# Score and logit units in pairs, the shared rows of scale and shift back on VectorE, three idle products on TensorE

## The chip, the cores and the metric

The kernel runs on one core of a Trainium2 chip. The metric is the time of one execution on the device in microseconds (us); lower is better. TensorE (PE in the rows; PEld are its weight loads) multiplies, VectorE (DVE) and ScalarE (ACT) do the elementwise work, GpSimd (POOL) and SyncE (SP) mostly issue transfers. Each engine takes its instructions in order and meets the others through semaphores.

## The reference

One layer of a decoder trunk over 256 tokens of width 1024, all in float32. What the change touches lies in the first half, the mixing sub-layer:

- `mod = silu(c) @ w_ada + b_ada` gives six rows of 1024: shift, scale and gate for each of the two sub-layers. Row sections 0 and 1 (shift and scale of the first norm) are needed before anything else can be projected: `h = rms_norm(x) * (1 + scale) + shift`.
- `z = h @ w_in` is one wide projection, cut into blocks.
- The token indexer: for each of 8 heads `score += iw * relu(iq @ ik.T)`, causal, then the 64 best keys of each query.
- Attention over those keys: 8 heads of `logits = q @ k.T / 8 + bias`, softmax, times v.
- In parallel a gated linear recurrence (HGRN2) runs in eight levels over the sequence; both branches are projected, gated, merged, projected again and added to x.

The second sub-layer routes each token to 4 of 32 experts. All 32 experts' weights (some 400 MB) are streamed from HBM; that is the longer part of the run.

## The kernel before

All weights of the first sub-layer come through a ring of six 1 MB slots (`raw_ring`), loaded by SyncE in one fixed order (`mixer_stream`): tiles `ada` 0 to 7 (the weights of sections 0 and 1), `in` 0, 1, 2, `ada` 8 to 11, `in` 3, and so on. A slot is loaded again when its last reader has signalled: `slot_read` waits on `ada_used` for an `ada` tile and on `z_mm` for an `in` tile. So `in` 3 is issued only after block 1 of the projection (`z_mm` 2).

**Start.** VectorE builds a row sum `acc` for each section: four tiles, two rows of 128x1024 weights each, one `scalar_tensor_tensor` per row (L939; the first row of a section L937), in `ada_tile`. TensorE then adds `acc` up over the partitions and turns it into columns with 8 products of one column each (`ada_columns`, L1565), and signals `ada_mm`. Two rows are an exception (`SHARED_ADA = (6, 7)`): the second row of tiles 6 and 7 isn't added by VectorE, but goes through TensorE, which runs 8 one-column products with the weights themselves for each (L1560) into the same sum of section 1. With both sections there, VectorE makes scale and shift ready (L960, L961), and ScalarE and VectorE write `hT`, which the projection reads.

**Projection.** `z_block(n)` runs 16 products of 128x128 by 128x256 (block 0 at L1621; the others at L1625 and L1636). In the trace each float32 product is two weight loads and two matmul records. Blocks 3 and 7 are cut into parts (`z_open`, `z_part`, L1648): 4 products ahead, and the other 12 dealt out between the units of the indexer and of the attention.

**Units.** A unit u is two products with 64 rows of weights (L1666 scores, L1686 logits): even units use rows 0 to 63, odd ones rows 64 to 127, and write PSUM bank 2 or 3. Units 0 to 3 have 128 columns to a product, units 4 to 7 have 256. After each unit come one or two products of block 3 or 7. A score unit's result is read by ScalarE (relu, L713) and summed by VectorE (L1050); unit u waits for relu u-2. A logit unit's result is read by VectorE itself (L1083); unit u waits for that of u-2.

**After the logits.** VectorE takes the maxima (L1092, L1094), ScalarE runs the exponentials, TensorE runs blocks 8 and 9, transposes the probabilities (L1700) into banks 2 and 3, and ScalarE copies them out (L744). ScalarE's order there is: block 8 out of PSUM, block 9 out of PSUM (L703), then the six copies. VectorE meanwhile has the sums of section 3 and the first levels of the recurrence; TensorE's level products (L1731 for level 0, L1740 for the others) wait for its operands (`lvl_x`).

The order on every engine is written out by hand; there is no planner.

Of the kernel before, what the change touches and what calls it, by code (L numbers as in the profile page):

```python
# [22 lines left out]
P = 128  # L23
# [11 lines left out]
ATT_H, ATT_D = 8, 64  # L35
# [53 lines left out]
def build(nc, x, c, w_ada, b_ada, norm_mix_w, w_in, hgrn_lb_logits, hgrn_norm_w, rel_bias, w_proj_a,  # L89
# [3 lines left out]
    TT, KC = T // P, D // P  # L93
# [15 lines left out]
    with ctx:  # L109
        def sem(name):  # L110
            return ctx.enter_context(nc.semaphore(name))
# [5 lines left out]
        ident = sb("ident", [P, P], F32)  # L117
        iota = sb("iota", [P, NEVER + 1 + SLOTS], F32)
        x_sb = sb("x_sb", [P, TT, D], F32)
# [20 lines left out]
        with mix:  # L140
# [17 lines left out]
            cc = sb("cc", [P, 4, KC], F32, mix)  # L158
# [33 lines left out]
        ps = ctx.enter_context(nc.psum_tensor("ps", [P, 8, 512], F32))  # L192
# [22 lines left out]
        c_exp = sem("c_exp")  # L215
        acc_ready = sem("acc_ready")
        ada_mm = sem("ada_mm")
        ada_rows = sem("ada_rows")
        mod_ready = sem("mod_ready")
        sq_done = sem("sq_done")  # L220
        ln_in = sem("ln_in")
# [12 lines left out]
        brow_ready = sem("brow_ready")  # L234
# [109 lines left out]
        def raw(s):  # L344
            return raw_ring[:, s, :]
# [14 lines left out]
        def tile_at(kind, n):  # L360

            s, full = place[(kind, n)]
            a, w = tile_src(kind, n).shape[1:]
            return raw(s)[:, 0:a * w].rearrange("p (a w) -> p a w", a=a), raw_full[s], full
# [61 lines left out]
            return 4 if n % 2 == 0 else 6  # L426

        BROW_BANKS = (4, 5, 6, 7, 4, 5, 6, 7)
        SHARED_ADA = (6, 7)
        H_ORDER = (0, 2, 1, 3, 4, 6, 5, 7)  # L430

        def z_bank(n):
# [10 lines left out]
        def _(sp):  # L443
            def slot_read(kind, i):

                if kind == "ada":
                    sp.wait_ge(ada_used, i + 1)
                    if i in SHARED_ADA:
                        sp.wait_ge(ada_rows, SHARED_ADA.index(i) + 1)
                elif kind == "in":  # L450
                    sp.wait_ge(z_mm, i + 1)
                elif kind == "out":
                    sp.wait_ge(out_mm, 4 + i + 1)
                else:
                    sp.wait_ge(proj_mm, 2 * i + 2)

            sp.dma_start(x_sb[:, :, :], x[0].rearrange("(t p) d -> p t d", p=P)).then_inc(ld_x, 16)
            for n, (kind, i) in enumerate(stream):
# [3 lines left out]
                dst, full, _ = tile_at(kind, i)  # L462
# [70 lines left out]
            for p, (g, q) in enumerate(END):  # L533
# [7 lines left out]
                for piece in range(len(cuts) - 1):  # L541
                    cols = slice(cuts[piece], cuts[piece + 1])
                    for ab in range(2):
                        s = slot_of(g, q, ab)
# [80 lines left out]
        def _(a):  # L625
# [60 lines left out]
            def evac_z(n, plain=False):  # L686
                a.wait_ge(z_mm, n + 1)
                bank = ps[:, z_bank(n), :]
                kind = Z_BLOCKS[n][0]
                if kind == "IKV":  # L690
                    rows = bank[:, T:T + 144].rearrange("p (t n) -> p t n", t=TT)
                    nc.scalar.activation(z[0:64, Z_IK, 0:T], bank[64:128, 0:T], ACT.Copy)
                    nc.scalar.activation(z[64:128, Z_IK, 0:T], bank[64:128, 0:T], ACT.Copy)
                    nc.scalar.activation(z[:, Z_IK, T:T + 16].rearrange("p (t n) -> p t n", t=TT), rows[:, :, 0:8], ACT.Copy,
                                         scale=ATT_H ** -0.5 * ATT_D ** -0.5).then_inc(ik_ready, 1)
                    nc.scalar.activation(z[0:64, Z_KV, 0:T], bank[0:64, 0:T], ACT.Copy)
                    nc.scalar.activation(z[64:128, Z_KV, 0:T], bank[0:64, 0:T], ACT.Copy)
                    nc.scalar.activation(z[:, Z_KV, T:T + 128].rearrange("p (t n) -> p t n", t=TT), rows[:, :, 8:72],
                                         ACT.Copy).then_inc(z_ready, 1)
                elif kind == "GATE" and not plain:  # L700
                    nc.scalar.activation(z[:, Z_AT[n], :], bank, ACT.Sigmoid).then_inc(z_ready, 1)
                else:
                    nc.scalar.activation(z[:, Z_AT[n], :], bank, ACT.Copy).then_inc(z_ready, 1)  # L703
# [33 lines left out]
                                             bias=small[:, 40 + hd:41 + hd],  # L737
                                             accum_out=small[:, 56 + hd:57 + hd]).then_inc(probs_ready, 1)
            evac_z(8)
            evac_z(9)  # L740
            a.wait_ge(brow_out, 16)
            for u in range(6):
                a.wait_ge(pT_mm, u + 1)
                nc.scalar.activation(pT[:, u // 2, 4 * (u % 2):4 * (u % 2) + 4, :],  # L744
                                     ps[:, 2 + u % 2, :].rearrange("p (h t) -> p h t", h=4),
                                     ACT.Copy).then_inc(pT_ready, 1)
            a.wait_ge(hg_lin, 1)
            nc.scalar.activation(lx1, lx1, ACT.Exp, scale=-1.0).then_inc(hg_exp, 1)
            a.wait_ge(z_ready, 9)
# [156 lines left out]
        def _(v):  # L906
# [18 lines left out]
            def ada_tile(s, n):  # L925

                dst = acc[:, s % 2, :]
                if s >= 2 and n == 0:

                    v.wait_ge(ada_mm, s - 1)  # L930
                w, full, at = tile_at("ada", 4 * s + n)
                v.wait_ge(full, at)
                rows = 1 if 4 * s + n in SHARED_ADA else 2
                for jj in range(rows):
                    j = 2 * n + jj
                    if j == 0:
                        step(V.tensor_scalar(dst, w[:, 0, :], cc[:, 1, 0:1], None, ALU.mult))  # L937
                        continue
                    ins = V.scalar_tensor_tensor(out=dst, in0=w[:, jj, :], scalar=cc[:, 1, j:j + 1], in1=dst,  # L939
                                                 op0=ALU.mult, op1=ALU.add)  # L940
                    if jj < rows - 1:
                        step(ins)
                    else:
                        after(ada_used, 4 * s + n + 1, ins)
                if n == 3:
                    V.tensor_copy(small[:, 66:67], dst[:, 1023:1024]).then_inc(acc_ready, 1)
# [90 lines left out]
            for tt in range(TT):  # L1037
                S = (tt + 1) * P
                for hp in range(4):
                    u = 4 * tt + hp  # L1040
# [33 lines left out]
            for tt in range(TT):  # L1074
                for hp in range(4):
                    u = 4 * tt + hp
                    v.wait_ge(logit_mm, u + 1)
                    n0, w = (0, 1) if tt == 0 else (1, 2)
# [455 lines left out]
        def _(pe):  # L1534
            mm = nc.tensor.matmul
# [15 lines left out]
            def ada_columns(s):  # L1551

                if s == 1:
                    pe.wait_ge(rows_ready, 1)
                    for n in SHARED_ADA:
                        w, full, at = tile_at("ada", n)
                        j = 2 * (n % 4) + 1
                        pe.wait_ge(full, at)
                        for k in range(KC):
                            last = mm(ps[:, 5, k:k + 1], w[:, 1, P * k:P * k + P], cc[:, 1, j:j + 1],  # L1560
                                      start=(n == SHARED_ADA[0] and k == 0), stop=False)
                        last.then_inc(ada_rows, 1)
                pe.wait_ge(acc_ready, s + 1)
                for k in range(KC):
                    last = mm(ps[:, 4 + s, k:k + 1], acc[:, s, P * k:P * k + P], upper[:, 1, 0:1],  # L1565
                              start=(s == 0 and k == 0), stop=(k == KC - 1))
                last.then_inc(ada_mm, 1)

            def transposes(src, bank, tt, sig):
# [26 lines left out]
            for j in range(2):  # L1596
                last = tr(ps[:, 5, 32 + j:56:2], ffn_rows[:, j:256:2], ident[0:12, 0:12])
# [46 lines left out]
            def z_part(n, lo, hi):  # L1644
                w = tile_at("in", n)[0]
                for m in range(lo, hi):
                    j, k = m // KC, m % KC
                    last = mm(ps[:, z_bank(n), T * j:T * j + T], w[:, k, P * j:P * j + P], hT[:, k, :], start=(k == 0), stop=(k == KC - 1))  # L1648
                if hi == 2 * KC:
                    last.then_inc(z_mm, 1)  # L1650
# [8 lines left out]
            for u in range(8):  # L1659
                tt, S = u // 4, (u // 4 + 1) * P  # L1660
                if u >= 2:
                    pe.wait_ge(relu_ready, u - 1)

                r, lo = u % 4, 64 * (u % 2)
                for j in range(2):
                    last = mm(ps[:, 2 + u % 2, j * S:(j + 1) * S],  # L1666
                              z[lo:lo + 64, Z_IQ + r // 2, T * j + tt * P:T * j + tt * P + P],
                              z[lo:lo + 64, Z_IK, 0:S], start=True, stop=True)
                last.then_inc(score_mm, 1)
                z_part(3, 4 + 3 * u // 2, 4 + 3 * (u + 1) // 2)  # L1670
            ada(2)
            for n in range(4, 7):
                z_block(n)
# [5 lines left out]
            for u in range(8):  # L1679
                tt, S = u // 4, (u // 4 + 1) * P  # L1680
                if u >= 2:
                    pe.wait_ge(logit_ready, u - 1)

                r, lo = u % 4, 64 * (u % 2)
                for j in range(2):
                    last = mm(ps[:, 2 + u % 2, j * S:(j + 1) * S],  # L1686
                              z[lo:lo + 64, Z_QB + r // 2, T * j + tt * P:T * j + tt * P + P],
                              z[lo:lo + 64, Z_KV, 0:S], start=True, stop=True)
                last.then_inc(logit_mm, 1)
                z_part(7, 4 + 3 * u // 2, 4 + 3 * (u + 1) // 2)  # L1690
            z_block(8)
            z_block(9)

# [434 lines left out]
```

## Time and profile before

| | before |
|---|---|
| median of 3 runs | 1233.46 us (1232.19 to 1233.62) |
| the profiled execution, its own time | 1233.96 us |
| its span, first to last instruction | 1232.1 us |
| TensorE busy | 1131.0 us (92%) |
| VectorE, ScalarE, GpSimd busy | 392.9, 194.6, 14.4 us |
| from HBM | 463.93 MB, mean 379 GB/s |

The shares are averages over two very different parts: up to about 300 us the first sub-layer, where the transfers pause now and then, and after it the stream of experts at some 430 GB/s. Busy shares don't tell what a change is worth; the place of each wait in the chain does.

### The profile page before, as it was taken

The numbers are of one execution on the slowest core, as the hardware profiler recorded it, in microseconds if no ns is written. First come the engines' busy times: TensorE is split into PE (matmuls) and PEld (weight loads), VectorE is DVE, ScalarE is ACT, GpSimd is POOL, SyncE is SP. The second block draws the span as 40 slices with busy tenths as digits, with TensorE's granted clock in tenths as the row PEclk, the third lists the DMA queues.
The fourth block names the chain that finished last, engine by engine and source line by source line (L and its number), as shares of the span: only waits on it lengthen the run. The fifth ranks groups of instructions, "written<-read, shape, count | busy, mean of one in ns | idle before, by whom it ended". The sixth has DMA issues, their size and how long they took to land.

```text
span 1232.1 us, 14388 instructions
## 1 busy us (share of the span) xinstructions
PE 1131.0 (92%) x5725; PEld 579.0 (47%) x5725; DVE 392.9 (32%) x830; ACT 194.6 (16%) x417; POOL 14.4 (1%) x27
## 2 busy tenths in 40 slices
PE   7999999999999998989798979898988989897996
PEld 5877899888334242424242433324242424242432
DVE  6466992534513030303030312212130303030424
ACT  3123523102111010102020201101010101020102
POOL 0020000000000000000000000000000000000000
PEclk9999999999999999999999999999999999999999
DMA  9993763776999999999999999999999999999995
GB/s 359 325 312 108 276 205 103 273 307 267 396 410 430 410 430 432 431 429 432 431 429 432 429 431 431 430 432 431 429 432 429 431 432 429 432 430 431 426 418 228
DMA packets 71066, 467.05 MB, mean 379 GB/s; under 512 B 8532, under 2 KB 33416, under 8 KB 45560
## 3 DMA queue, kind: packets, MB, share of 16 engines
q1 hardware_dynamic: 68384, 460.11, 90.5%
q0 software_dynamic: 1616, 6.23, 1.4%
q8 instruction: 24, 0.39, 0.1%
q10 hardware_dynamic: 1032, 0.23, 0.1%
q14 instruction: 10, 0.08, 0.0%
HBM read 463.93 MB, written 2.62 MB: 379 GB/s over the span
## 4 chain that ended last, share of the span: by engine, by line
PE 73%; DMA 24%; DVE 1%; issue 1%; SPq 1%; ACT 0%; DVEq 0%; ACTq 0%
PE ps L1922 22%; DMA raw_b<-in_w_mlp_dram 22%; PE ps L1944 17%; PE ps L1625 7%; PE ps L1902 4%; PE ps L1894 3%; PE ps L1954 3%; PE ps L1787 2%; PE ps L1636 2%; PE ps L1797 2%; DMA raw_ring<-in_w_mlp_dram 2%; PE ps L1648 1%; PE ps L1740 1%; PE ps L1621 1%; DMA raw_ring<-in_w_ada_dram 1%
## 5 line engine op out<-in xcount | busy, mean ns | idle before, releaser
L1922 PE MATMUL ps<-raw_b,xs 128*64 128x512 f32 x1216 | 335.8, 609 | 47.9 <-DMA raw_b<-in_w_mlp_dram 25.1
L1922 PE MATMUL ps<-raw_ring,xs 128*64 128x512 f32 x784 | 248.0, 629 | 29.8 <-DMA raw_ring<-in_w_mlp_dram 29.8
L1922 PEld LDWEIGHTS ps<-raw_b,xs 128*64 128x64 f32 x1216 | 109.9, 140 | 262.5 <-issue 230.9
L1944 PE MATMUL ps<-raw_ring,hidden_work 128*64 128x512 f32 x752 | 219.6, 595 | 1.3 <-DVE hidden_work L1386 0.7
L1402 DVE COPY hs_lin<-ps 128x512 f32<-128x512 f32 x16 | 11.0, 690 | 532.2 <-PE ps L1922 532.2
L1922 PEld LDWEIGHTS ps<-raw_ring,xs 128*64 128x64 f32 x784 | 75.9, 144 | 117.1 <-issue 79.3
L1944 PE MATMUL ps<-raw_b,hidden_work 128*64 128x512 f32 x272 | 113.3, 595 | 0.0
L1944 PEld LDWEIGHTS ps<-raw_ring,hidden_work 128*64 128x64 f32 x752 | 67.4, 137 | 71.7 <-issue 70.1
L1625 PE MATMUL ps<-hT,raw_ring 128*128 128x256 f32 x416 | 91.4, 379 | 0.0
L843 ACT ACTIVATE h<-ps 128x512 f32<-128x512 f32 x16 | 9.6, 597 | 479.6 <-PE ps L1922 479.6
L1625 PEld LDWEIGHTS ps<-hT,raw_ring 128*128 128x128 f32 x416 | 78.6, 190 | 10.9 <-issue 0.5
L1944 PEld LDWEIGHTS ps<-raw_b,hidden_work 128*64 128x64 f32 x272 | 33.9, 137 | 70.7 <-issue 70.2
L1902 PE MATMUL ps<-ysb,st 128*128 128x512 f32 x128 | 58.6, 596 | 0.8 <-DVE ysb L1354 0.8
L939 DVE SCALAR_TENSOR_TENSOR acc<-raw_ring,cc,acc 128x1024 f32<-128x1024 f32 x40 | 51.4, 1285 | 6.9 <-DMA raw_ring<-in_w_ada_dram 5.5
L832 ACT ACTIVATE xs<-ps,ffn_col 128x128 f32<-128x128 f32 x120 | 43.5, 468 | 30.3 <-PE ps L1894 30.3
L1365 DVE TENSOR_TENSOR hidden_work<-ps,b1T 128x256 f32<-128x256 f32 x128 | 45.2, 416 | 7.4 <-PE ps L1954 6.1
L1894 PE MATMUL ps<-pick,h_parts 128*128 128x128 bf16 x720 | 42.8, 219 | 0.0
L1894 PEld LDWEIGHTS ps<-pick,h_parts 128*128 128x128 bf16 x720 | 41.6, 98 | 1.0 <-issue 0.8
L1341 DVE TENSOR_SCALAR pick_g<-iota,route 128x64 f32<-128x64 f32 x64 | 15.7, 309 | 70.5 <-PE ps L1885 70.4
L1349 DVE TENSOR_TENSOR hT<-hT,ps 128x512 f32<-128x512 f32 x56 | 35.1, 680 | 3.0 <-PE ps L1904 2.5
L1902 PEld LDWEIGHTS ps<-ysb,st 128*128 128x128 f32 x128 | 23.0, 191 | 26.3 <-issue 24.7
L1787 PE MATMUL ps<-bias,raw_ring 128*128 128x256 f32 x128 | 28.1, 380 | 0.7 <-issue 0.7
(318 smaller groups left out, 895.3 us busy)
## 6 DMA issues: line engine op xcount, KB each, us to landing
raw_b<-in_w_mlp_dram SPq DMA_DIRECT2D x88, 2048.0 KB, 17.0
raw_ring<-in_w_mlp_dram SPq DMA_DIRECT2D x87, 2048.0 KB, 16.7
raw_ring<-in_w_ada_dram SPq DMA_DIRECT2D x24, 1024.0 KB, 8.3
raw_ring<-in_w_in_dram SPq DMA_DIRECT2D x20, 1024.0 KB, 6.9
raw_ring<-in_w_mlp_dram SPq DMA_DIRECT2D x14, 1024.0 KB, 12.1
raw_b<-in_w_mlp_dram SPq DMA_DIRECT2D x6, 1024.0 KB, 11.9
raw_ring<-in_w_out_dram SPq DMA_DIRECT2D x4, 1024.0 KB, 8.6
extra_tile<-in_w_mlp_dram SPq DMA_DIRECT2D x2, 2048.0 KB, 11.9
```

The source lines that it names most:

```text
L832: last = nc.scalar.activation(xs[:, k, :], ps[:, at + bank, P * (k % 4):P * (k % 4) + P], ACT.Identity, scale=ffn_col[:, 32 + k:33 + k], b ...
L939: ins = V.scalar_tensor_tensor(out=dst, in0=w[:, jj, :], scalar=cc[:, 1, j:j + 1], in1=dst, op0=ALU.mult, op1=ALU.add)
L1349: V.tensor_tensor(dst, dst, ps[:, Y_BANKS[n], :], ALU.add).then_inc(y_added, 1)
L1365: V.tensor_tensor(dst[:, 4 * hf:4 * hf + 4, half_cols(ab)], ps[:, bank + hf, :].rearrange("p (c s) -> p c s", c=4)[:, :, half_cols(ab)], b ...
L1625: last = mm(bank[:, T * j:T * j + T], w[:, k, P * j:P * j + P], hT[:, k, :], start=(k == 0), stop=(k == KC - 1))
L1636: last = mm(bank[:, T * tt:T * tt + T], hT[:, k, tt * P:(tt + 1) * P], w[:, k, :], start=(k == 0), stop=(k == KC - 1))
L1787: last = mm(ps[:, 2 * (u % 2) + bk, T * j:T * j + T], w[:, k, lo:lo + P], src[:, k, :], start=(k == 0), stop=(k == 3))
L1894: last = mm(ps[:, bank + k // 4, P * (k % 4):P * (k % 4) + P], h_parts[:, tt, part, d_cols(k)], pick[:, tt, :], start=(tt == 0 and part == ...
L1902: last = mm(ps[:, Y_BANKS[n], :], st[:, rows], ysb[:, cols], start=True, stop=not bias)
L1922: last = mm(ps[64 * ab:64 * ab + 64, nb, :], xs[:, 2 * i + j, SLOTS * ab:SLOTS * ab + SLOTS], expert_slot(slot_of(g, i, ab))[:, 2 * FF * j ...
L1944: last = mm(ps[64 * ab:64 * ab + 64, 4 + nb, :], act[:, 4 * i + j, SLOTS * ab:SLOTS * ab + SLOTS], expert_slot(slot_of(g, W1_TILES + i, ab ...
L1954: last = tr(ps[:, bank, P * c:P * c + P], hs[:, 512 * hf + c:512 * hf + 512:4], ident[:, :])
```

## The change

It has four parts.

1. The 16 one-column products on the weights of tiles 6 and 7 go, with their semaphore `ada_rows`; VectorE adds those two rows like all others. SyncE no longer waits for `ada_rows`.
2. Ahead of the second sum, TensorE runs three products of the identity with 512 columns of x into bank 7; nobody reads them. They wait until ScalarE has emptied bank 7 (`brow_ready` 8).
3. Score and logit units run in pairs: after units 1, 3 and 5 come four products of block 3 or 7, after the others none. The last part of the block, with its signal `z_mm`, so comes after unit 5, and units 6 and 7 stand behind it.
4. ScalarE takes block 9 out of PSUM after the six copies of the probabilities and not before them.

```diff
-        SHARED_ADA = (6, 7)
...
                 if kind == "ada":
                     sp.wait_ge(ada_used, i + 1)
-                    if i in SHARED_ADA:
-                        sp.wait_ge(ada_rows, SHARED_ADA.index(i) + 1)
...
             evac_z(8)
-            evac_z(9)
             a.wait_ge(brow_out, 16)
             for u in range(6):
                 a.wait_ge(pT_mm, u + 1)
...
                                      ACT.Copy).then_inc(pT_ready, 1)
+            evac_z(9)
             a.wait_ge(hg_lin, 1)
...
-                rows = 1 if 4 * s + n in SHARED_ADA else 2
-                for jj in range(rows):
+                for jj in range(2):
...
-                    if jj < rows - 1:
+                    if jj == 0:
                         step(ins)
...
                 if s == 1:
                     pe.wait_ge(rows_ready, 1)
-                    for n in SHARED_ADA:
-                        w, full, at = tile_at("ada", n)
-                        j = 2 * (n % 4) + 1
-                        pe.wait_ge(full, at)
-                        for k in range(KC):
-                            last = mm(ps[:, 5, k:k + 1], w[:, 1, P * k:P * k + P], cc[:, 1, j:j + 1],
-                                      start=(n == SHARED_ADA[0] and k == 0), stop=False)
-                        last.then_inc(ada_rows, 1)
+                    pe.wait_ge(brow_ready, ATT_H)
+                    for _ in range(3):
+                        mm(ps[:, 7, :], ident[:, :], x_sb[:, 0, 0:512], start=True, stop=True)
                 pe.wait_ge(acc_ready, s + 1)
                 for k in range(KC):
                     last = mm(ps[:, 4 + s, k:k + 1], acc[:, s, P * k:P * k + P], upper[:, 1, 0:1],
-                              start=(s == 0 and k == 0), stop=(k == KC - 1))
+                              start=(k == 0), stop=(k == KC - 1))
...
                 last.then_inc(score_mm, 1)
-                z_part(3, 4 + 3 * u // 2, 4 + 3 * (u + 1) // 2)
+                if u in (1, 3, 5):
+                    z_part(3, 2 * u + 2, 2 * u + 6)
...
                 last.then_inc(logit_mm, 1)
-                z_part(7, 4 + 3 * u // 2, 4 + 3 * (u + 1) // 2)
+                if u in (1, 3, 5):
+                    z_part(7, 2 * u + 2, 2 * u + 6)
```

## Rows read from the trace of the kernel before

**Rows 1.** The page: the chain that ended last, by engine.
```profile
PE 73%; DMA 24%; DVE 1%; issue 1%; SPq 1%; ACT 0%; DVEq 0%; ACTq 0%
```

**Rows 2.** Windows: length, busy (records) of PE, PEld, DVE, ACT, POOL; PEclk, DMA share, GB/s.
```profile
245.00:250.00 5.00, 5.00 (x25) 4.41 (x24) 2.07 (x3) 0.00 (x0) 0.00 (x0) 1.00 0.02 6
...
400.00:1200.00 800.00, 722.25 (x3654) 282.74 (x3650) 165.75 (x382) 91.47 (x200) 0.00 (x0) 0.97 1.01 429
```

**Rows 3.** The chain of waits in order of time: start, length (us), what.
```profile
27.30 6.83 PE ps L1560 x32
34.13 3.43 PE ps L1565 x16
...
38.83 8.72 PE ps L1621 x32
...
61.43 1.78 PE ps L1648 x8
63.21 0.64 PE ps L1666 x4
63.85 0.63 PE ps L1648 x2
...
65.11 1.06 PE ps L1648 x4
...
69.14 1.06 PE ps L1666 x4
...
76.75 1.72 PE ps L1548 x4
...
99.19 1.73 PE ps L1648 x8
...
114.46 6.91 PE ps L1625 x32
...
145.21 1.78 PE ps L1544 x16
```

**Rows 4.** Two lines' weight loads: duration ns least/median/most, first and last start.
```profile
L1560 PEld LDWEIGHTS ps<-cc,raw_ring x32: 333/333/334, 27.1 to 33.7; 128*128 128x128 f32 x32
...
L1625 PEld LDWEIGHTS ps<-hT,raw_ring x416: 190/190/192, 47.2 to 236.9; 128*128 128x128 f32 x139
```

**Rows 5.** Timeline of VectorE, 20 to 32 us: start, us, line, operation, count, idle before.
```profile
21.76 5.25 DVE L939 SCALAR_TENSOR_TENSOR acc<-raw_ring,cc,acc 128x1024 f32<-128x1024 f32 x4
27.95 1.29 DVE L939 SCALAR_TENSOR_TENSOR acc<-raw_ring,cc,acc 128x1024 f32<-128x1024 f32 x1 [0.94 <-DMA raw_ring<-in_w_ada_dram]
```

**Rows 6.** Timeline, 54 to 55 us: SyncE's issue of tile `in` 3.
```profile
54.48 0.37 SPq L469 DMA_DIRECT2D raw_ring<-in_w_in_dram  x1
```

**Rows 7.** DMA issues, 54 to 61 us: count, KB, us from issue to landing.
```profile
raw_ring<-in_w_in_dram SPq DMA_DIRECT2D x1, 1024.0 KB, 5.0
```

**Rows 8.** Windows of PE alone: length, busy (records), PEclk, DMA share, GB/s.
```profile
54.00:56.00 2.00, 2.00 (x11) 1.00 0.72 257
...
424.00:430.00 6.00, 3.31 (x12) 0.81 1.01 434
598.00:606.00 8.00, 5.31 (x26) 1.00 1.00 428
```

**Rows 9.** Who waited for whom, 63 to 115 us: total us, times, longest.
```profile
DVE bias L1083 <- PE ps L1686: 11.6, 8, 4.1
```

**Rows 10.** Timeline, 98 to 152 us: VectorE's last logit unit; ScalarE's block 9.
```profile
113.50 0.88 DVE L1083 SCALAR_TENSOR_TENSOR bias<-ps,bias 128x256 f32<-128x256 f32 x2 [0.80 <-PE ps L1686]
...
128.31 0.60 ACT L703 ACTIVATE z<-ps 128x512 f32<-128x512 f32 x1 [2.31 <-PE ps L1636]
```

**Rows 11.** Windows of VectorE alone: length, busy (instructions), PEclk, DMA share, GB/s.
```profile
114.40:154.60 40.20, 38.05 (x46) 1.00 0.69 242
```

**Rows 12.** Timeline, 153.5 to 155.5 us: VectorE's operands of level 1, TensorE's loads of them.
```profile
153.88 0.69 DVE L1159 TENSOR_TENSOR level_x<-z 128x512 f32<-128x512 f32 x1
...
154.63 0.97 PEld L1740 LDWEIGHTS ps<-level_x 128*128 128x128 f32 x8
```

More of the change, by code:

```diff
@@ L217, in build @@
         ada_mm = sem("ada_mm")
-        ada_rows = sem("ada_rows")
         mod_ready = sem("mod_ready")
```

## The prediction

> **What bounds the kernel now.** I read the page's chain first, then windows, then the chain in order of time, then VectorE's and the transfers' rows at each place that the diff touches. The chain is 73% TensorE and 24% transfers [rows 1]. From 400 to 1200 us the transfers run at share 1.01 and 429 GB/s [rows 2]: that part is as long as its bytes. But the expert stream starts into ring slots that the first sub-layer must give back; at 245 to 250 us, TensorE fully busy, the transfers stand at 0.02 [rows 2]. So a microsecond that TensorE saves before that is passed on to the end, and I cost the change there alone. The profiled execution took 1233.96 us, 0.5 over the median of 1233.46; the sum is made against 1233.96 and I don't shift it.
>
> **Part 1 and 2: the shared rows and the three products.** TensorE loses the 16 one-column products, 6.83 us from 27.30 [rows 3]. VectorE gains two rows of 1.31 us (four take 5.25 [rows 5]). Its first four end at 27.01; tile 6's second row ends at 28.3, which covers the 0.94 us wait for tile 7 [rows 5]; two more rows end at 30.9, the signal is out at about 31.1. That is 1.7 us later than now, and TensorE's idle products lie beside it: a product of 512 columns took 0.86 us (two in 1.72 [rows 3]), three take 2.6 us at that rate and 5.2 us at half of it, so they end between 29.9 and 32.5. The second sum starts between 31.2 and 32.5, not at 34.13. I take 32.0.
>
> What the three products are worth beyond that is the clock. The granted-clock column says 1.00 throughout, but a 128x128 weight load takes 333 ns at 27 to 34 us and 190 ns from 47 us on [rows 4], and eight one-column products take 3.43 us at 34 us but 1.78 us at 145 us [rows 3]: the first is the level of 1.2 GHz, the second 2.4 GHz. Block 0 takes 8.72 us where a later block takes 6.91 [rows 3], so the clock rises inside it, once TensorE has dense 128-row products. One-column products, busy as they look, had not raised it. The three products are such dense work for up to 5.2 us, against the 8.72 us of the block that saw the rise, so I take it that the clock is up when the sum begins. Bounds: up, the eight take 1.78 and block 0 takes 6.91; not up, 3.43 and 8.72.
>
> The step to block 0 stays 1.27 us (37.56 to 38.83), and blocks 1 and 2 take 13.88 us (47.55 to 61.43) [rows 3]. With the clock up: 32.0 + 1.8 + 1.3 + 6.9 + 13.9 = 55.9, 5.5 us before the 61.43 at which block 3 now begins. Without: 32.5 + 3.4 + 1.3 + 8.7 + 13.9 = 59.8, 1.6 us.
>
> What is late next is block 3's tile. It is issued at 54.48, when block 1 ends, and lands 5.0 us later, at 59.5 [rows 6, 7]. Issued 5.5 us earlier it doesn't land 5.5 us earlier, because the transfers ahead of it are queued: only what was idle in 54 to 56, 0.28 of 2 us, can be recovered [rows 8]. So it lands at about 58.9, TensorE waits 3 us for it, and 2.5 us of the 5.5 stay. The two ends for the early part are then 2.5 us with the clock up and 1.6 with it down, nearly one answer. GpSimd's write of the bias rows waits for the last row sum and goes out 1.7 us later; it shares the same full transfer engines, and its reader is needed tens of microseconds on. SyncE's dropped waits came true before it reached them.
>
> A new wait of 3 us can cost the clock. After an idle of 2.69 us (6.00 less 3.31 busy) the mean clock of 424 to 430 was 0.81; after as much idle (8.00 less 5.31) that of 598 to 606 was 1.00 [rows 8]: it happens or not. The stretch at 0.81 is 6 x 0.19 = 1.1 us of clock lost; as its upper end I take the 1.8 us that block 0 loses now. The Trainium skill, "TensorE: Matmul & The Clock Gate" (section "Why this matters for your kernels"), warns against idle gaps between bursts of products for this reason. By that rule the clock falls and the early part is 0.7 us; these two rows disagree with each other, so it is a rival below and not the forecast.
>
> **Part 3: scores in pairs.** In the chain a unit of two 128-column products takes 0.64 us, one of 256 columns 1.06; one product of block 3 between them takes 0.63, two take 1.06 [rows 3]. A product inside a block takes 6.91/16 = 0.43, so each turn between 64-row and 128-row weights costs 0.21 us, on both sides. Now there are 16 turns, and four units of each size with eight pieces (four of 0.63, four of 1.06) are 13.6 us. In pairs there are eight turns, the last into the section's sum that follows (76.75 [rows 3]): 8 x 0.21 = 1.6 us saved, if the turn inside a pair, from rows 0-63 to rows 64-127, is free. No row shows that turn. Bounds: 0.21 us as for the others (0.8 us saved), or the odd unit beside the even one (below). I take free, between the two. The buffers allow pairs: a pair and its four products take 1.06 + 1.92 = 3.0 us and ScalarE and VectorE work on both units meanwhile. The last two units have nothing behind them, so VectorE ends its sums 1 us later against TensorE; it has 4.1 us to spare before the first logits [rows 9].
>
> **Logits in pairs.** TensorE saves the same 1.6 us between 99.19 and 114.46 [rows 3], but here VectorE is next. Its last unit starts 0.17 us after the product and ends at 114.38 [rows 10]. In pairs the products end at 114.46 + 0.0 - 1.83 = 112.63 (the turn into block 8 comes after); unit 6 is there at 111.78, VectorE reads it until 112.85 and unit 7 until 113.74: 0.64 us earlier, not 1.6. From there VectorE is busy 38.05 of 40.20 us until 154.6 [rows 11], the rest being the steps between instructions, and TensorE meets it there: operands of level 1 end at 154.57, TensorE's load starts at 154.63 [rows 12]. So of the logits' gain 0.64 us stays, plus at most 0.1; I take 0.7, and TensorE will stand at level 1 for about 1 us. With a paid turn inside the pairs it is -0.2.
>
> **Part 4: block 9's copy.** ScalarE was idle 2.31 us before it and spends 0.60 on it [rows 10]; the probabilities' copies start up to 0.5 us earlier. Between nothing and 0.5; it lies before level 1, where VectorE decides, so I count nothing. Without that cover it would be a gain.
>
> **Sum.** 2.5 + 1.6 + 0.7 = 4.8 us off 1233.96: 1229.1 us.
>
> **Rivals.**
> *The clock is not up, or falls again.* For it: the 32.5 us end of the idle products is close; a 3 us idle follows. Not up, the early part is 1.6: 1230.0. Up and fallen at the wait, 2.5 - 1.8: 1231.0. Not up, and up later in block 0 than now, nothing is left of the early part beyond 0.2: 1231.4. Against it: the idle products are 128 rows by 512 columns, denser than what stood there.
> *The turn inside a pair is paid.* Scores 0.8, logits -0.2, early 2.5: 3.1, 1230.9. For it: every turn in the rows costs. Against it: the two units use other rows.
> *Even and odd unit run side by side.* Then a pair costs half its products, 2 x 0.43 + 2 x 0.85 = 2.6 us more in the scores and about 1.7 more through VectorE in the logits: 1224.8. Against it: the order is two products of one unit, then two of the other, so at most their edges meet (0.1 or 0.2 us a pair). The Trainium skill, "TensorE: Matmul & The Clock Gate" (section "Part 3: Packing small matmuls — row/col tiling"), says that products with weights in distinct row groups run concurrently; no row here shows it.
> *Slower: the clock stays low through the scores.* If it falls in the wait for block 3, what follows is half 64-row units, and the one-column products show that a busy TensorE alone doesn't raise it: 13.6 us of scores at half rate cost up to 13 more, 1237 to 1239. It decides once more than the 4.8 us of the sum go that way, that is with over 9.6 us at half rate. Against it: four dense products stand in each pair.
> That the change does nothing is excluded: its turns and products are gone from the program.
>
> **How the numbers follow.** Forecast 0.53 (1228.0 to 1230.0 by itself), clock 0.26, paid turn 0.10, side by side 0.07, slower 0.04. A measurement of this kernel can tell 0.2%, about 2.5 us, from no change, so faster means under 1231.0: forecast, side by side, three quarters of the clock cases and half of the paid turns, 0.84; slower 0.04; the rest, 0.12, the same. The range from 1226.3 to 1231.6 leaves out the full side by side and the slow case, and some of the late clocks.
>
> **What would show it.** Weight loads of the second sum at 190 ns and block 0 at 6.9 us; block 3 starting near 58.9 us with TensorE waiting for a transfer; scores 1.6 us shorter; TensorE waiting about 1 us for VectorE at level 1. It is wrong if block 0 is still at half rate, if the rows inside a pair show a load that waits, or if the shift at 300 us is not there at the end.

## The result and the profile after

The changed kernel takes 1225.58 us (median of 5, 1224.85 to 1228.38) against 1233.46 us before: ratio 0.9941, 95% interval 0.9928 to 0.9954. That is 7.9 us, where 4.8 were forecast with a range down to 1226.3. The profiled execution took 1224.96 us with a span of 1223.2.

Lines have moved: the idle products are L1552, section 1's sum L1555 (L1565 before), block 0 L1611 (L1621), block 3 and 7 in parts L1638 (L1648), score units L1656 (L1666), logit units L1677 (L1686), the maxima L1087 (L1092), level 1 L1732 (L1740). The chain of waits of the changed kernel (start, length in us, what), beside [rows 3]:

```profile
27.85 5.33 PE ps L1552 x6
33.18 1.86 PE ps L1555 x16
...
36.31 8.83 PE ps L1611 x32
...
52.08 7.32 DMA raw_ring<-in_w_in_dram
...
59.44 1.99 PE ps L1638 x8
61.44 0.65 PE ps L1656 x8
62.09 1.92 PE ps L1638 x8
...
66.59 1.07 PE ps L1656 x8
...
70.66 1.91 PE ps L1543 x4
72.57 20.72 PE ps L1615 x96
93.29 1.73 PE ps L1638 x8
...
103.16 1.17 PE ps L1677 x8
...
106.16 1.23 DVE small L1087
...
146.29 2.05 PE ps L1732 x16
```

Read it in four steps. Block 3 begins at 59.44, not 61.43: 2.0 us gained. From there to the next whole block it is 13.13 us (72.57 less 59.44), where it was 17.04 (78.47 less 61.43): 3.9 us. From block 7's first product to VectorE's maxima it is 12.87 us (106.16 less 93.29), where it was 15.2 (114.38 less 99.19, [rows 3, 10]): 2.35 us. From the logits' end to level 1 nothing changes, about 40.1 us both times (106.13 to 146.24 against 114.38 to 154.57, [rows 12]). Together 8.3 us at level 1, and the span is 8.9 us shorter. Of the first 2.0 us a part may belong to the execution and not to the change (see the pairs alone, below).

The row that carries the surplus is the pair: two units, eight records, in 0.65 us. One unit alone took 0.64 [rows 3]. The weight loads say the same. First a unit of the kernel before, then a pair of the changed one, timeline (start, us, engine, line, operation, count, idle before):

```profile
63.13 0.52 PEld L1666 LDWEIGHTS ps<-z 64*128 64x128 f32 x4 [0.33 <-issue]
```

```profile
61.37 0.53 PEld L1656 LDWEIGHTS ps<-z 64*128 64x128 f32 x8 [0.33 <-issue]
61.37 0.72 PE L1656 MATMUL ps<-z 64*128 64x128 f32 x8
...
66.52 1.14 PE L1656 MATMUL ps<-z 64*128 64x256 f32 x8
```

Eight loads are busy as long as four were: TensorE works on both units of a pair at once. In the trace their matmul records start by twos, some 13 ns apart.

### The profile page after: what moved, and what is told of

Same layout as the page of the kernel before. It is cut to its first block, busy times and chain, and to the rows that moved or that the text cites. A ratio compares the mean times of both kernels' runs of the same rounds, so it can differ in the third digit from the quotient of the medians.

```text
span 1223.2 us, 14336 instructions
## 1 busy us (share of the span) xinstructions
PE 1118.6 (91%) x5699; PEld 568.9 (47%) x5699; DVE 395.4 (32%) x832; ACT 194.2 (16%) x417; POOL 14.4 (1%) x27
## 4 chain that ended last, share of the span: by engine, by line
PE 69%; DMA 25%; DVE 4%; issue 1%; SPq 1%; ACT 0%; DVEq 0%; ACTq 0%
PE ps L1914 22%; DMA raw_b<-in_w_mlp_dram 22%; PE ps L1936 17%; PE ps L1615 7%; PE ps L1894 4%; PE ps L1886 3%; PE ps L1946 3%; PE ps L1779 2%; PE ps L1789 2%; DMA raw_ring<-in_w_mlp_dram 2%; PE ps L1638 1%; PE ps L1732 1%; DVE acc L934 1%; PE ps L1611 1%; DMA raw_ring<-in_w_ada_dram 1%
## 5 line engine op out<-in xcount | busy, mean ns | idle before, releaser
L934 DVE SCALAR_TENSOR_TENSOR acc<-raw_ring,cc,acc 128x1024 f32<-128x1024 f32 x42 | 54.0, 1285 | 6.4 <-DMA raw_ring<-in_w_ada_dram 4.9
```

## The experiments

**Is it the halves of the rows, or the turns?** Theory A: the two units of a pair run side by side because their weights lie in rows 0 to 63 and 64 to 127. Theory B: a pair is short because it has fewer turns. The test keeps the pairs and gives both units of each the same half; VectorE's readers follow the new order, and the logits are changed alike.

```diff
-                        hd = 4 * (hp // 2) + hp % 2 + 2 * j
+                        r = (0, 2, 1, 3)[hp]
+                        hd = 4 * (r // 2) + r % 2 + 2 * j
...
-                r, lo = u % 4, 64 * (u % 2)
+                r = (0, 2, 1, 3)[u % 4]
+                lo = 64 * (r % 2)
```

> The changed kernel, but the two units of a pair take weights from the same half of the rows (order of the units 0, 2, 1, 3 in place of 0, 1, 2, 3). Theory A, the two units of a pair run side by side because their weights lie in different halves: now they can't, a pair takes 1.06 us (128 columns) or 1.92 us (256) in place of 0.65 and 1.07, the scores grow by 2.6 us and the logits by 1.7 us at VectorE's end; about 1229.9 us. Theory B, the pair is short because it has fewer turns between 64-row and 128-row weights, whatever half: nothing changes, about 1225.6 us.

Measured: 1230.48 us, ratio 0.998 (0.9965 to 0.9994). Its chain:

```profile
59.12 3.68 PE ps L1640 x8
62.80 1.09 PE ps L1659 x8
...
68.82 1.92 PE ps L1659 x8
...
76.50 20.72 PE ps L1617 x96
97.22 1.73 PE ps L1640 x8
...
111.81 1.23 DVE small L1089
```

A pair in one half takes 1.09 and 1.92 us, in two halves 0.65 and 1.07. Theory A stands; B, that the turns are the whole of it, falls. The 1.09 tells one thing more: 0.21 for one turn and 0.88 for four products, so a second unit in the same half follows the first at no cost. (The turn that the forecast called free, from one half to the other, stands alone in no run: there the units overlap.) For pairs that don't overlap the forecast's sizes come out here. The scores take 17.38 us (59.12 to 76.50), of which the first four products, 3.68 in place of 1.78, are 1.90 too many; the rest is 15.5, 1.6 less than before. Block 7 to the maxima takes 14.59, 0.6 less. Those 3.68 us are a fall of the clock, as in the next run. Level 1 begins 5.6 us later than in the changed kernel's trace (151.93 and 146.29): 1.7 of them are the clock's (3.68 against 1.99), 4.3 the halves' (2.6 in the scores, 1.7 in the logits), less 0.3 as block 3 begins sooner.

**Parts 1, 2 and 4 without the pairs.** The units dealt out singly again in the changed kernel:

```diff
-                if u in (1, 3, 5):
-                    z_part(3, 2 * u + 2, 2 * u + 6)
+                z_part(3, 4 + 3 * u // 2, 4 + 3 * (u + 1) // 2)
```

and the same for block 7.

> The changed kernel with the units dealt out singly again, as before the change (part 3 undone). If the pairs carry 6.3 us (3.9 us in the scores, 2.35 us at VectorE's end of the logits), as the two traces say: about 1231.5 us. If the clock and the row sums carried the surplus over the forecast, it stays under 1229 us. Both theories of the pair say the former.

Measured: 1233.66 us, ratio 0.9999 (0.9988 to 1.001), 2.2 us above what the pairs' 6.3 alone would make. The other parts alone give nothing that can be measured; the interval leaves room for 1.5 us. The chain, and a window of TensorE (length, busy, clock, DMA share, GB/s), show why:

```profile
50.90 8.03 DMA raw_ring<-in_w_in_dram
...
58.97 3.68 PE ps L1638 x8
62.65 0.64 PE ps L1656 x4
```

```profile
58.00:66.00 8.00, 7.03 (x26) 0.79 0.91 296
```

Block 3 begins at 58.97, where the forecast had 58.9, and waits for its tile, though 1.13 us and not 3. Its first four products take 3.68 us in place of 1.78: the clock is at 0.79 in the mean of 58 to 66 us, and this eats 1.9 of the 2.5 us. Against the changed kernel's 1.99 it is 1.7 us, most of those 2.2. The first unit starts at 62.65 where it started at 63.21 [rows 3]. The Trainium skill's warning about idle gaps ("TensorE: Matmul & The Clock Gate", section "Why this matters for your kernels") speaks of longer gaps than this 1.13 us; here the measurement decides.

This isn't the single units' doing: TensorE's code up to block 3 is the changed kernel's. Of seven profiled executions with that code, four waited 1.13 to 2.29 us for the tile (this one, the one before, and below part 4 undone and VectorE's two instructions) and took 3.60 to 3.78 us for the four products; the changed kernel and the two halves of the pairs (below) waited 0.42 to 1.06 us and took 1.99. So by the start of the first unit (63.21 before) the early part of the change gives 1.8 to 2.2 us in three executions and 0.4 to 0.6 in four.

**The pairs alone**, in the kernel before:

```diff
-                z_part(3, 4 + 3 * u // 2, 4 + 3 * (u + 1) // 2)
+                if u in (1, 3, 5):
+                    z_part(3, 2 * u + 2, 2 * u + 6)
```

> The kernel before with part 3 alone (units in pairs). If the parts add up: 1233.5 less 6.3, about 1227.2 us, with scores of 13.1 us from block 3's first product to block 4 in place of 17.0. If the pairs only work together with the earlier start: over 1229 us.

Measured: 1227.6 us, ratio 0.995 (0.9934 to 0.9967). The pairs bring 5.7 us by themselves (1233.3 for the kernel before beside it; 4.1 to 8.1 by the interval), with the same lengths:

```profile
60.01 1.89 PE ps L1648 x8
61.90 0.65 PE ps L1666 x8
...
67.05 1.07 PE ps L1666 x8
```

Whether the rest of the change adds something to the pairs isn't told apart: the intervals of this kernel and the changed one overlap. Nor do the traces settle it. Block 3 begins at 60.01 here and at 61.43 in the kernel before, with the same code up to there; so up to 1.4 of the 2.0 us that the changed kernel's early part gained can be the execution's.

**The three idle products taken out** of the changed kernel:

```diff
-                    for _ in range(3):
-                        mm(ps[:, 7, :], ident[:, :], x_sb[:, 0, 0:512], start=True, stop=True)
```

> The changed kernel without the three idle products. Forecast's theory, they are worth the clock: the sum of section 1 at 1.2 GHz (3.43 us) and block 0 at 8.7 us, block 3 begins 0.9 us later, about 1226.5 us. Rival, they are worth nothing since the sum then starts 2 us earlier, at 31.2 us, and block 3 waits for its tile or block 0 is slow in both: within 0.4 us of the changed kernel, about 1225.6 us.

Measured: 1225.79 us, ratio 0.9932 (0.9915 to 0.9948): no difference that shows. The rival was right, and the chain shows both halves of it:

```profile
31.10 3.56 PE ps L1553 x16
...
35.93 9.22 PE ps L1609 x32
...
52.09 7.17 DMA raw_ring<-in_w_in_dram
...
59.30 1.99 PE ps L1636 x8
```

The sum starts 2.1 us earlier and runs at half rate, block 0 is slow in both (9.22 and 8.83 us; 6.91 at the full rate), and block 3 waits for its tile in both: 59.30 here, 59.44 with the products.

**Why block 0 was slow with them.** Windows of the changed kernel (length, busy of PE, PEld, DVE, ACT, POOL, clock, DMA share, GB/s), from the end of the idle products on:

```profile
33.40:36.80 3.40, 2.12 (x16) 2.03 (x17) 1.60 (x5) 1.20 (x3) 0.00 (x0) 1.00 1.27 342
36.80:40.20 3.40, 3.40 (x9) 2.68 (x8) 1.55 (x10) 0.73 (x2) 0.00 (x0) 0.50 1.05 355
```

The clock is granted at 1.00 while the sum runs (1.86 us, the 2.4 GHz level), and at 0.50 (1.2 GHz) in the 3.4 us from 36.8 on, the first of block 0, after one-column products and 1.27 us of waiting for `hT`. So the products raised the clock and the stretch behind them lost it. Two more idle products in that stretch, and nothing else:

```diff
                 last.then_inc(ada_mm, 1)
+                if s == 1:
+                    for _ in range(2):
+                        mm(ps[:, 7, :], ident[:, :], x_sb[:, 0, 0:512], start=True, stop=True)
```

> The changed kernel with two more idle products between section 1's sum and block 0, and nothing else. Theory, the clock raised by the three products is lost in that gap: block 0 at 6.9 us; but block 3 then waits for its tile, which lands some 59 us in, and may lose the clock there, so under 0.5 us of it arrives: about 1225.5 us. Rival, the gap's clock is worth its 1.9 us by itself: about 1223.7 us.

Measured: 1225.43 us, ratio 0.9942 (0.9926 to 0.9958): no gain that shows, as the first theory had it. The path was another one in the profiled execution:

```profile
30.83 3.34 PE ps L1555 x16
34.17 3.62 PE ps L1560 x4
37.79 7.05 PE ps L1614 x32
...
51.77 7.52 DMA raw_ring<-in_w_in_dram
59.34 1.99 PE ps L1641 x8
```

Here the first three products ran sooner (23.98 to 28.50), TensorE then stood 2.34 us before the sum, and the sum and the two products ran at half rate; block 0 ran at nearly the full one (7.05). Block 3 still begins at 59.34, because its tile is not there sooner. So what the three products raise isn't sure to last until the sum: of the ten profiled kernels that have them, the sum took 1.7 to 2.0 us in eight and 3.3 to 3.6 in two, this one and the next.

**Block 3's tile one place earlier**, ahead of the last tile of section 2:

```diff
-    ada_after = {2: 4, 7: 1, ...
+    ada_after = {2: 3, 3: 1, 7: 1, ...
```

> The changed kernel with block 3's tile loaded one place earlier, ahead of the last tile of section 2 (behind three of its tiles, not four). Theory, TensorE's start of block 3 is set by this tile's landing, and the clock can fall in that wait: no wait there, 0.4 to 2 us faster than the changed kernel. Rival, block 2's end sets it as much (0.4 us of wait in the trace): under 0.5 us.

Measured: 1224.19 us, ratio 0.9924 (0.9911 to 0.9937); the median is 1.4 us below the changed kernel's, the intervals overlap, so a gain isn't shown. The wait is gone from the chain, block 3 follows block 2's last products:

```profile
56.01 3.52 PE ps L1621 x32
59.53 1.78 PE ps L1638 x8
```

But it begins no sooner than in the changed kernel (59.44): in this execution block 0 took 9.73 us.

**Part 4 undone**:

```diff
             evac_z(8)
+            evac_z(9)
...
                                      ACT.Copy).then_inc(pT_ready, 1)
-            evac_z(9)
```

> The changed kernel with ScalarE's copy of block 9 ahead of the six copies of the probabilities again (part 4 undone). The forecast's theory, VectorE decides until level 1 and this lies beside it: no difference, within 0.4 us of the changed kernel. Rival, the copies of the probabilities stand in the chain: 0.5 us slower.

Measured: 1226.11 us, ratio 0.9951 (0.9933 to 0.9968), not told apart from the changed kernel. From the maxima to level 1 its trace has 40.12 us (108.38 to 148.50), the changed kernel's 40.13: part 4 is worth nothing there, as forecast.

**Each half of the pairs.** Pairs in the scores alone, then in the logits alone (the other units singly, with the lines above):

> The changed kernel with pairs in the scores alone; the logit units singly again. Theory, the scores' pairs pass on all that TensorE saves there, 3.9 to 4.2 us of the 6.3 to 8, and the logits' pairs the 2.3 us that VectorE gains: about 1228 us. Rival, the scores' gain is lost before the logits: about 1231 us.

> The changed kernel with pairs in the logits alone; the score units singly again. By the same theory 3.9 to 4.2 us slower than the changed kernel, about 1229.7 us. Rival, VectorE's end of the logits makes nothing of it: 1231.5 us or more.

Measured: 1228.2 us (0.9936 to 0.9968 of before) and 1229.12 us (0.9951 to 0.9975). Against the changed kernel's 1225.58 the logits' pairs are worth 2.6 us and the scores' 3.5 us, where the traces say 2.35 and 3.9. Each interval still overlaps the changed kernel's, but leaves out its rival (about 1231, and 1231.5 or more). In the traces level 1 begins at 148.76 and 150.01 us against 146.29: 2.5 and 3.7 us later, as the theory has it for both.

**TensorE's stand at level 1.** In the changed kernel TensorE waits there for VectorE (engine, tile, line, waited for: total us, times, longest):

```profile
PE ps L1732 <- DVE level_x L1154: 1.3, 1, 1.3
```

Two of VectorE's instructions out of that chain, the masks' copy to where it waits ahead of the logits, the zeroing to ahead of section 2's sums:

```diff
+            step(V.memset(aT[:, :, :, :], 0.0))
             ada_section(2)
...
             mod_section(2)
+            v.wait_ge(ld_small, 16 * N_SMALL)
+            step(V.tensor_copy(masks..., z...))
...
             after(max_ready, 1, ...)
-            v.wait_ge(ld_small, 16 * N_SMALL)
-            step(V.tensor_copy(masks..., z...))
...
-            step(V.memset(aT[:, :, :, :], 0.0))
```

> The changed kernel with two of VectorE's instructions taken out of its chain between the logits and level 1: the masks' copy (0.69 us) goes ahead of the first logit unit, where VectorE waits 2.2 us, and the zeroing of the recurrence's matrix (0.91 us and a 0.28 us step) ahead of section 2's sums. Theory, VectorE's chain sets TensorE's start of level 1 (TensorE stood 1.3 us there): 1.3 us faster, about 1224.3 us, and the stand is gone. Rival, something else is late there by as much: no difference.

Measured: 1224.69 us, ratio 0.9928 (0.9915 to 0.9941); the median is 0.9 us lower, the intervals overlap. The stand is gone, level 1 follows level 0 at once:

```profile
59.16 3.60 PE ps L1638 x8
...
73.89 20.72 PE ps L1615 x96
...
145.38 0.89 PE ps L1723 x8
146.27 1.79 PE ps L1732 x16
```

It begins at 146.27, no sooner than the changed kernel's 146.29, because this execution lost 1.6 us on block 3's first products. From the next whole block on (73.89 here, 72.57 there) level 1 comes 1.3 us sooner, which is what the theory said.

**All of it together**: the changed kernel with the tile first, VectorE's two instructions moved and the two products ahead of block 0.

> The changed kernel with both (tile first, VectorE's two instructions moved) and two idle products more, between section 1's sum and block 0, where TensorE waits 1.3 us for its operand. Theory, the clock that the first three products raise falls again in that gap, and dense products there hold it: block 0 takes 6.9 us and not 8.8, about 1222 us. Rival, products there don't hold it: block 0 still at 8.8 us and 0.5 us later, about 1224 us.

Measured: 1221.23 us (1220.8 to 1221.83), ratio 0.9898 (0.9884 to 0.9912), clear of the changed kernel's interval. The chain:

```profile
32.27 1.68 PE ps L1555 x16
33.95 1.82 PE ps L1560 x4
35.77 6.92 PE ps L1614 x32
42.71 14.18 DMA raw_ring<-in_w_in_dram
56.94 1.99 PE ps L1641 x8
```

The sum, the two idle products behind it and block 0 all run at the full clock, and block 3 begins 2.5 us earlier than in the changed kernel; from the next whole block to level 1 it is 72.4 us (70.26 to 142.64), as with VectorE's two instructions moved alone. And the same without the first three products (the lines taken out as above):

> The best kernel so far (tile first, VectorE's two instructions moved, two idle products ahead of block 0) without the three products ahead of the sum. Theory, the three raise the clock and the two keep it: without the three the sum is at 3.5 us and block 0 above 8 us, some 1 us slower than with them, about 1222.3 us. Rival, the two alone raise it, or the earlier start of the sum (31.1 us) makes up for it: no difference, about 1221.2 us.

```profile
31.10 3.54 PE ps L1553 x16
34.65 3.44 PE ps L1558 x4
38.09 6.91 PE ps L1612 x32
```

Measured: 1222.93 us, ratio 0.9914 (0.99 to 0.9927), 1.7 us slower by the medians. The intervals just overlap, the times don't (the fastest here is 1222.19, the slowest there 1221.83), and in the traces block 3 begins at 58.88 in place of 56.94. The sign is the theory's; its detail fell: the two products alone bring block 0 to 6.91 us, but at half rate they and the sum end 2.3 us later. So in these runs the three are worth something only where what they bring is kept and nothing later is waited for anyway.

## Why the prediction was wrong, point by point

- **The step that failed is the pair.** The forecast took the turn inside a pair as free and the products of its two units one after the other: 1.06 and 1.92 us to a pair. Measured 0.65 and 1.07; the two lots of pairs bring 6.25 us in the trace, where 2.3 were forecast, and 5.7 by the medians of the run with nothing else changed. Its argument against running side by side, that the order is two products of one unit and then two of the other so that only their edges meet, is wrong: the second unit's products don't wait for the first's. That case stood among the rivals with 0.07; its 1224.8 is 0.8 us from the median. The Trainium skill's sentence on products in distinct row groups ("TensorE: Matmul & The Clock Gate", section "Part 3: Packing small matmuls — row/col tiling") agrees with these rows, 0.65 against 1.09 in one half. No row of before held two units in a row, and the forecast set its doubt about the order above the rule without a row for either.
- **Scores**: 1.6 forecast (8 x 0.21 is rather 1.7), 3.9 measured. The count of turns and their 0.21 us hold (1.92 for four products behind a pair, 1.91 for the section's sum), the rest is the overlap: 2 x 0.43 + 2 x 0.85 = 2.6 less 0.2 lost on the first four products (1.99 in place of 1.78).
- **Logits**: mechanism right, size off. VectorE was next, TensorE stood at level 1 for 1.3 us (about 1 was forecast), but with the overlap both last units are there sooner, and VectorE ends 2.35 us earlier, not 0.64.
- **Early part**: 2.5 forecast, 2.0 in the profile, of which up to 1.4 may be the execution's. The row sums (signal at 31.1 forecast; 31.2 measured), the length of the three products (5.33, just over the upper bound of 5.2) and the rise of the clock before the sum held in this execution. Block 0 at 6.9 us did not: the clock fell in the stretch ahead of it, a place that the forecast passed over while it weighed the later wait. It cost little, since block 3's tile landed at 59.4 (58.9 forecast) and hid it. Of what the clock was to bring by itself, 0.9 us, the run without the products shows nothing: block 3 begins at 59.30 there.
- **Wait for the tile**: 0.4 us in the profile and not 3 us, as block 0 was 1.9 us slower and the sum began 1.2 us later (33.18) than taken. In four other executions with the same code of TensorE up to there (1.13 to 2.29 us of wait) the fall of the clock stands behind the wait, and costs the four products 1.6 to 1.8 us against the changed kernel: the clock rival's second case, with 0.26 for the rival as a whole. That it isn't in the changed kernel's own profile is the luck of that execution.
- **Part 4**: nothing, as forecast. **The shift passed on to the end**: held, 8.3 us at level 1, 8.9 in the span.

The measured time fell outside the range because the upper bound of the overlap was worked out and then left outside as unlikely; with the same numbers and the bound kept, 1224.8 would have been its end.

## What to carry to other kernels

Products whose weights fill only half of the rows belong next to partners in the other half: two units in a row took the time of one, with nothing changed but the order. Before crediting a gain, look for what is next: here a tile's landing capped the early part and VectorE's chain the logits, and moving both (with the clock held) gave 4.4 us more. Idle products that raised the clock were worth nothing where the stretch behind them lost it again or a transfer was waited for anyway. And two traces of the same code can differ by more than the term that one reads from them: here by 1.4 us in the early part.

## What the runs showed of the hardware that was not expected

Two units written as A, A, B, B ran as if their products had been dealt out alternately: eight records in 0.65 us, starting by twos, against 1.09 in one half. A fall of the clock came after one-column products and 1.27 us of waiting, though in the kernel before the same products between blocks at 145 us kept their 1.78 us [rows 3]. The clock also fell behind waits for a tile as short as 1.13 us, in four executions. And with block 0 at the full rate and the wait for the tile at 0.37 us, the time varied by 1.0 us over four runs, where the changed kernel's five varied by 3.5; that the one comes from the other isn't shown.
